# A hybrid decoder layer on eight cores: layer norm ahead of the first high halves, map outputs in banks of their own, four more weight groups in halves, first loads of x and weights alternating

## The chip, the cores and the metric

The kernel runs on one Trainium2 chip, with the same program on its 8 cores. Each core computes 128 of the 1024 positions, with no exchange between cores: what it needs of the positions before its own it computes itself (32 positions of history, so tiles of 160, 146 or 130 columns). The metric is the device time of the slowest core in microseconds (us). Engines are called by their names or as the profile has them: TensorE (PE; PEld is its weight load), VectorE (DVE), ScalarE (ACT), GpSimd (POOL) and SyncE (SP), which issues the loads.

## The reference, cut to what matters

```python
h = rmsnorm(x, norm_mix)                          # 1024 channels
proj = h @ w_in + b_in                            # conv_val | conv_gate | pool_in | gate_a | gate_b
u = causal_dwconv(conv_val * sigmoid(conv_gate))  # 31 taps per channel
ya = silu(layernorm(u)) @ conv_w_out
pooled = trailing means of pool_in over 2/4/8/16 positions - pool_in
yb = (pooled @ pool_w per group) * pool_scale
x = x + (sigmoid(gate_a) * ya + sigmoid(gate_b) * yb) @ mix_w_out
a, g = split(causal_dwconv(rmsnorm(x, norm_ffn) @ w_up))   # 2 x 2816 channels, 3 taps
x = x + (gelu(a) * g) @ w_down
out = rmsnorm(x, norm_final)
```

## The kernel before

Activations lie channels first: 8 tiles of 128 channels by the core's columns. All weights come as one stream of 124 groups of 512 KB (128 partitions by 1024 floats), in the order in which TensorE uses them, into a ring of 18 buffers (`raw`). SP issues a group's load when the group 18 places before it has been used up. A group is named by kind and number: `g`, `v` (gate and value of the convolution branch, 8 each, alternating), `b` (gate_b), `p` (pool_in), `a` (gate_a), `w` (two groups that hold the maps of the pooled branch, four outputs w0 to w3), `o` (conv_w_out), `x` (mix_w_out), `u` (up) and `d` (down). The order is g0, v0, ..., g7, v7, b0 to b7, p0 to p7, a0 to a6, two w, a7, o0 to o7, x0 to x7, and then u and d mixed. Most groups are one output tile: 8 products of 128 x 128 weights, added up in one PSUM bank.

A group is used in one of two ways. A *native* group is multiplied as it is, in fp32. A *split* group is first cut into a bf16 high half (`w_hi`, made by ScalarE, L323) and a bf16 low half (`w_lo`, the rest, made by VectorE, L497), and TensorE then does three bf16 products for each one (L751 to L753): hi by the activation's low half, hi by hi, lo by hi. The lists NATIVE and SPLIT (L65, L66) say which. Tables HI_STEP and LO_STEP (L117 to L120) say at which group of their own loop ScalarE and VectorE make the halves of a later group.

Each engine runs its own program in order, and semaphores join them. The convolution (8 channel tiles) is shared by ScalarE (12 taps, L408), POOL (19 taps, L686) and VectorE (sum over taps, L541), beside TensorE's g, v and b groups. Then comes the layer norm over channels: TensorE forms the mean with a matrix of 1/1024 (L740, ahead of p0), VectorE subtracts it (L546, at p1), ScalarE squares (L360), POOL adds eight squares up to two tiles (L698, L699), TensorE forms the variance (ahead of p5), ScalarE takes the root (L332), VectorE inverts and scales (L491, L553), and ScalarE applies swish to z (L369, at p6, p7 and a0). z's high half is made by ScalarE (L377) and its low half by VectorE (L565), for the o-groups. The pooled branch goes in parallel: ScalarE evicts p (L393), POOL forms window sums (L663 to L675), VectorE takes the difference (L523), TensorE multiplies with w, and VectorE evicts these map outputs, scaled by the gate (L559, four of them at the second w, four at a7). After each o-group VectorE multiplies by gate_a and adds the other branch (a *merge*: L590 and L592); the x-groups multiply the merged tiles `mg`. ScalarE and POOL make its halves `mg_hi`, `mg_lo` for the split x-groups (L423, L707). After each x-group VectorE adds x (L580), scales (L582) and makes a low half for the first u-groups (L586).

An output tile may start when the tile that last held its bank has been evicted. BANK_OF (L132) gives the banks in turn, modulo 6, for all outputs up to a7; o and x use banks 0 to 3. The function `evicted` names the semaphore: for a map output it is the count of L559.

At the start SP loads x in two halves, then the stream, with the parameters behind its third group. TensorE runs 13 warm-up matmuls, the mean of squares of x's first half, then g0 on x scaled by its gain, with the second half of the mean put between the two halves of g0.

Of the kernel before, what the change touches and what calls it, by code (L numbers as in the profile page):

```python
# [11 lines left out]
P = 128  # L12
# [66 lines left out]
WARM = 13  # L79
# [71 lines left out]
def build(nc, x, par_in, gain_in, stream, out):  # L151
# [9 lines left out]
    with ctx:  # L161
# [84 lines left out]
        def over_tiles(t, k):  # L246
            return t.unsqueeze(1).broadcast_to([P, k, t.shape[-1]])

        par_loaded, gain_loaded, out_stored, root_ready = sems(
            "par_loaded", "gain_loaded", "out_stored", "root_ready")  # L250
# [11 lines left out]
        ln_mean, ln_d, ln_sqd, ln_var, ln_std, ln_inv, ln_n, z_done, z_hi_done, z_lo_done = sems(  # L262
            "ln_mean", "ln_d", "ln_sqd", "ln_var", "ln_std", "ln_inv", "ln_n", "z_done", "z_hi_done", "z_lo_done")
# [29 lines left out]
        def _(sp):  # L293
            for i, (k0, k1) in enumerate(HALVES):
                a = HEAD + k0 * T if i else 0
                sp.dma_start(head_t[:, a:HEAD + k1 * T], x[:, a:HEAD + k1 * T]).then_inc(x_loaded[i], 16)

            for n in range(NGROUPS):
# [8 lines left out]
                sp.dma_start(raw_of(n), stream[n * P:(n + 1) * P, :]).then_inc(raw_loaded[n % RAW], 16)  # L307
                if n == 2:
# [8 lines left out]
        def _(act):  # L317
# [16 lines left out]

            act.wait_ge(consts, 2)
# [607 lines left out]
```

## Time and profile before

| | |
|---|---|
| times of two runs | 231.61 and 248.84 us, median 240.23 |
| profiled execution, its own time | 231.03 us |
| its span, core 0 (the slowest) | 229.2 us; all cores 227.0 to 229.2 |
| busy: PE, DVE, ACT, POOL | 215.8, 186.5, 167.3, 101.9 us |
| DMA | 67.45 MB, mean 294 GB/s, queue q1 at 88.7% of 16 engines |

The span is that of the slowest core from its first to its last instruction; the rest of the execution's time lies around it. Busy time is counted per engine, with pipelined operations overlapping, so a busy PE is not one at its peak. "Idle before" and the releaser after an arrow say how long an engine stood before an instruction and what ended that. The granted clock is the share of full speed that TensorE was given.

### The profile page before, as it was taken

What the parts mean: (1) busy time and instruction counts of PE and PEld (TensorE: products, weight loads), DVE (VectorE), ACT (ScalarE), POOL (GpSimd) and SP (SyncE); (2) the same over time, 40 slices, a digit from 0 to 9 for tenths busy, and PEclk for the clock granted to TensorE, in tenths of its full rate; (3) what the DMA queues carried; (4) which work ended last, traced back from release to release, by engine and by line L of the source; (5) the groups of instructions that cost most, each with busy time, mean ns of one, the idle gap of its engine ahead of it and who ended that gap; (6) DMA issues with size and microseconds to landing.
All of it is one profiled execution on the core that took longest, in us unless ns stands there. A gap on an engine that the chain in (4) does not pass through costs nothing.

```text
span 229.2 us, 5848 instructions; the slowest of 8 cores (227.0 to 229.2 us)
## 1 busy us (share of the span) xinstructions
PE 215.8 (94%) x2304; PEld 192.2 (84%) x2304; DVE 186.5 (81%) x267; ACT 167.3 (73%) x354; POOL 101.9 (44%) x81
## 2 busy tenths in 40 slices
PE   8899999999899999499999899999999999999990
PEld 8899999999899999499998797787787677767740
DVE  0389999999646879736898989999997997899972
ACT  5287989897269999118669698779677776786773
POOL 0028999998079910013454025632363233334320
PEclk9999999999999999679999999999999999999998
DMA  6999999999999999999999999999999999990002
GB/s 154 291 326 332 345 340 350 340 283 323 316 338 350 347 326 336 316 302 338 325 330 345 343 312 305 325 325 352 330 340 340 343 285 335 330 334 25 3 0 92
DMA packets 18746, 67.45 MB, mean 294 GB/s; under 512 B 2080, under 2 KB 2080, under 8 KB 18720
## 3 DMA queue, kind: packets, MB, share of 16 engines
q1 hardware_dynamic: 18720, 67.09, 88.7%
q8 instruction: 18, 0.29, 0.6%
q14 instruction: 8, 0.07, 0.1%
HBM read 66.56 MB, written 0.52 MB: 293 GB/s over the span
## 4 chain that ended last, share of the span: by engine, by line
PE 39%; DVE 32%; POOL 12%; issue 6%; ACT 5%; DMA 3%; SPq 0%; DVEq 0%; ACTq 0%; POOLq 0%
DVE w_lo L497 18%; POOL shared L686 12%; PE ps L748 11%; PE ps L751 7%; PE ps L753 6%; PE ps L752 6%; PE ps L765 5%; DVE shared L626 5%; DMA raw<-in_stream 3%; DVE acc L541 2%; DVE rstd L491 1%; ACT w_hi L323 1%; PE ps L740 1%; PE ps L761 1%; PE ps L763 1%
## 5 line engine op out<-in xcount | busy, mean ns | idle before, releaser
L497 DVE TENSOR_TENSOR w_lo<-raw,w_hi 128x1024 bf16<-128x1024 f32 x71 | 88.7, 1264 | 5.7 <-ACT w_hi L323 5.6
L323 ACT ACTIVATE w_hi<-raw 128x1024 bf16<-128x1024 f32 x71 | 74.2, 1047 | 2.2 <-DMA raw<-in_stream 2.2
L751 PE MATMUL ps<-h_lo,w_hi 128*128 128x130 bf16 x368 | 64.2, 220 | 2.0 <-DVE w_lo L497 1.2
L748 PE MATMUL ps<-xg,raw 128*128 128x160 f32 (+2 forms) x512 | 64.7, 289 | 0.0
L748 PEld LDWEIGHTS ps<-xg,raw 128*128 128x128 f32 x512 | 64.4, 190 | 0.0
L753 PE MATMUL ps<-h_hi,w_lo 128*128 128x130 bf16 x368 | 64.1, 219 | 0.0
L752 PE MATMUL ps<-h_hi,w_hi 128*128 128x130 bf16 x368 | 64.1, 219 | 0.0
L724 POOL TENSOR_TENSOR shared<-shared 128x128 f32<-128x128 f32 x22 | 26.5, 1202 | 57.8 <-DVE shared L626 29.9
L686 POOL TENSOR_TENSOR shared<-glu,par 128x2470 f32<-128x2470 f32 x8 | 38.2, 4816 | 16.0 <-DVE glu L531 15.8
L751 PEld LDWEIGHTS ps<-h_lo,w_hi 128*128 128x128 bf16 x368 | 35.7, 97 | 8.7 <-DVE w_lo L497 5.3
L752 PEld LDWEIGHTS ps<-h_hi,w_hi 128*128 128x128 bf16 x368 | 35.9, 98 | 3.8 <-issue 3.6
L541 DVE TENSOR_REDUCE acc<-shared 128x130 f32<-128x4030 f32 x8 | 34.8, 4349 | 1.6 <-POOL shared L686 1.5
L753 PEld LDWEIGHTS ps<-h_hi,w_lo 128*128 128x128 bf16 x368 | 35.6, 97 | 0.0
L408 ACT ACTIVATE shared<-glu,par 128x130 f32<-128x130 f32 x96 | 32.7, 514 | 3.4 <-DVE glu L531 3.3
L626 DVE SCALAR_TENSOR_TENSOR shared<-ps,par,shared 128x128 f32<-128x128 f32 x82 | 28.3, 348 | 6.2 <-ACT shared L454 4.8
L454 ACT ACTIVATE shared<-ps,par 128x128 f32<-128x128 f32 x41 | 18.4, 450 | 12.3 <-PE ps L753 12.2
L765 PE MATMUL ps<-raw,shared 128*128 128x512 f32 x48 | 23.2, 606 | 0.0
L751 PE MATMUL ps<-xg,w_hi 128*128 128x130 bf16 x88 | 17.5, 238 | 3.3 <-issue 3.3
L752 PE MATMUL ps<-xg,w_hi 128*128 128x130 bf16 x88 | 17.5, 238 | 0.0
L753 PE MATMUL ps<-xg,w_lo 128*128 128x130 bf16 x88 | 17.5, 238 | 0.0
L707 POOL TENSOR_TENSOR shared<-shared 128x130 bf16<-128x130 f32 x8 | 4.6, 575 | 25.3 <-ACT shared L423 25.3
L765 PEld LDWEIGHTS ps<-raw,shared 128*128 128x128 f32 x48 | 8.2, 190 | 5.7 <-issue 5.7
(114 smaller groups left out, 282.0 us busy)
## 6 DMA issues: line engine op xcount, KB each, us to landing
raw<-in_stream SPq DMA_DIRECT2D x124, 512.0 KB, 13.2
glu<-in_gain SPq DMA_DIRECT2D x1, 512.0 KB, 12.7
out<-sg SPq DMA_DIRECT2D x2, 256.0 KB, 2.2
head<-in_x SPq DMA_DIRECT2D x1, 352.0 KB, 3.5
par<-in_par SPq DMA_DIRECT2D x1, 328.0 KB, 9.7
head<-in_x SPq DMA_DIRECT2D x1, 320.0 KB, 5.1
```

Source lines behind the costliest of these rows:

```text
L323: act.activation(half_of(w_hi, n), raw_of(n), ACT.Copy).then_inc(hi_done, 1)
L408: act.activation(conv[m % CONV_BUFS][:, :, k], glu[:, m, k:k + N], ACT.Identity, bias=par1("conv_b", m) if k == 0 else 0.0, scale=par1("co ...
L497: vec.tensor_tensor(half_of(w_lo, m), raw_of(m), half_of(w_hi, m), ALU.subtract).then_inc(lo_done, 1)
L541: vec.tensor_reduce(acc[:, m, :], conv[m % CONV_BUFS], mybir.AxisListType.X, ALU.add).then_inc(added, 1)
L626: vec.scalar_tensor_tensor(up_conv[:, c % (2 * FR), :], u[:, k:k + OWN], par1("ffn_w", f * FTAPS + k), up_conv[:, c % (2 * FR), :], ALU.mu ...
L686: pool.tensor_tensor(conv[c % CONV_BUFS][:, :, ACT_TAPS:TAPS].rearrange("p n k -> p k n"), windows(glu[:, c, ACT_TAPS:ACT_TAPS + N], POOL_ ...
L724: pool.tensor_tensor(prod[:, p % FR, :], up_conv[:, (c - 1) % (2 * FR), :], up_conv[:, c % (2 * FR), :], ALU.mult).then_inc(prod_done, 1)
L748: return nc.tensor.matmul(dst, raw_of(n)[:, j * P:(j + 1) * P], x[0], start=start, stop=stop, skip_group_check=shared)
L751: nc.tensor.matmul(dst, hi, x_lo, start=start, stop=False, skip_group_check=shared)
L752: nc.tensor.matmul(dst, hi, x_hi, start=False, stop=False, skip_group_check=shared)
L753: return nc.tensor.matmul(dst, lo, x_hi, start=False, stop=stop, skip_group_check=shared)
L765: mm = nc.tensor.matmul(down_acc(h), x[0], half(raw_of(n), h), start=False, stop=c == FT - 1, skip_group_check=True)
```

## The change

The layer norm moves forward: the mean stands ahead of p1 instead of p0, the variance ahead of p3 instead of p5 and with four partial sums instead of two (one POOL addition less), the root, inverse and swish follow two steps earlier, and the table for the root is loaded ahead, at p0. On VectorE the layer norm's steps and the evictions of the map outputs come before the low halves of the same step. The map outputs w0 to w3 get the banks 4 to 7; the a-groups, o-groups and x-groups share banks 0 to 3, shifted by two. a0, a1, x2 and x3 become split groups. A table HI_FIRST sets the steps of the high halves of a0 to a7, x2 to x7 and u0 to u4, with the low half one step behind. At the start SP alternates halves of x and halves of the first weight group, TensorE's first half of g0 waits for the first half of the weights alone, the squares of x's second half come in two parts, ScalarE's queue loads a few bytes of each sixteenth row of the first eight groups into a tile that nothing reads (`first_rows`), SP waits for that behind its ninth group, and there are 10 warm-up matmuls instead of 13.

```diff
+MIX_NATIVE = 2
-NATIVE = [AT[kind, c] for kind in "bp" for c in range(KT)] + [AT["x", c] for c in range(KT // 2)] + [AT["a", 0], AT["a", 1], AT["u", 5]] + [AT["d", c] for c in NATIVE_DOWNS]
+NATIVE = [AT[kind, c] for kind in "bp" for c in range(KT)] + [AT["x", c] for c in range(MIX_NATIVE)] + [AT["u", 5]] + [AT["d", c] for c in NATIVE_DOWNS]
-WARM = 13
+WARM = 10
-MEAN_BEFORE = AT["p", 0]
+MEAN_BEFORE = AT["p", 1]
+ROOT_AT = AT["p", 0]
-VAR_BEFORE = AT["p", 5]
-STD_AT = AT["p", 5]
-INV_AT = AT["p", 5]
-SWISH_AT = [AT["p", 6], AT["p", 7], AT["a", 0]]
+VAR_BEFORE = AT["p", 3]
+STD_AT = AT["p", 3]
+INV_AT = AT["p", 3]
+SWISH_AT = [AT["p", 4], AT["p", 5], AT["p", 6]]
+HI_FIRST = {("a", 0): ("p", 2), ("a", 1): ("p", 3), ("a", 2): ("p", 4), ("a", 3): ("p", 5), ("a", 4): ("p", 6), ("a", 5): ("p", 7), ("a", 6): ("p", 7), ("a", 7): ("a", 0),
...
+    if GROUPS[_g] in HI_FIRST:
+        _hi = AT[HI_FIRST[GROUPS[_g]]]
+        _lo = _hi + 1
-BANK_OF = {o: i % 6 for i, o in enumerate(OUTS)}
+BANK_OF = {o: {"w": 4 + o[1], "a": (o[1] + 2) % 4}.get(o[0], i % 6) for i, o in enumerate(OUTS)}
...
-        BANK_OF[_kind, _c] = UP_BANKS[_c % len(UP_BANKS)] if _kind == "u" else _c % 4
+        BANK_OF[_kind, _c] = UP_BANKS[_c % len(UP_BANKS)] if _kind == "u" else (_c + 2) % 4
...
+                done = first_loaded if i == 0 else raw_loaded[0]
+                sp.dma_start(raw[:, k0 * P:k1 * P], stream[0:P, k0 * P:k1 * P]).then_inc(done, 16)
-            for n in range(NGROUPS):
+            for n in range(1, NGROUPS):
...
+                if n == 8:
+                    sp.wait_ge(rows_read, 16)
...
+            act.dma_start(first_rows[:, :], stream[0:8 * P:16, 0:16]).then_inc(rows_read, 16)
...
-            vec.tensor_tensor(sq[:, k0:k1, :], xs[:, k0:k1, :], xs[:, k0:k1, :], ALU.mult).then_inc(sq_v, 1)
+            for q0, q1 in QUARTERS[2:]:
+                vec.tensor_tensor(sq[:, q0:q1, :], xs[:, q0:q1, :], xs[:, q0:q1, :], ALU.mult).then_inc(sq_v, 1)
...
-                    mean(bank(VAR_BANK, 0, N), [(ln_sq[:, k, :], (sq_summed, 1)) for k in range(2)], ln_var)
-                weights_ready(n)
+                    mean(bank(VAR_BANK, 0, N), [(ln_sq[:, k, :], (sq_summed, 1)) for k in range(4)], ln_var)
+                if n == 0:
+                    pe.wait_ge(first_loaded, 16)
+                else:
+                    weights_ready(n)
```

The order of instructions shows three places that the prediction speaks of. The first is TensorE at the end of a7 (whose operands are `h_hi` and `h_lo`) and the start of o0 (its operands z_hi and z_lo are parts of `xg`). Before:

```order
L751 MATMUL ps<-h_lo,w_hi 128x130
L752 MATMUL ps<-h_hi,w_hi 128x130
L753 MATMUL ps<-h_hi,w_lo 128x130
L751 MATMUL ps<-xg,w_hi 128x130 [waits z_lo_done,yb_done,lo_done]
L752 MATMUL ps<-xg,w_hi 128x130
```

With the change:

```order
L769 MATMUL ps<-h_lo,w_hi 128x130
L770 MATMUL ps<-h_hi,w_hi 128x130
L771 MATMUL ps<-h_hi,w_lo 128x130
L769 MATMUL ps<-xg,w_hi 128x130 [waits z_lo_done,sga_done,lo_done]
L770 MATMUL ps<-xg,w_hi 128x130
```

o0 waited for `yb_done`, the evictions of the map outputs; now it waits for `sga_done`, the eviction of a4.

The second place is VectorE from the evictions of the map outputs (tile `sg` from `ps` and `par`) through the first merges (tile `shared` from `ps` and `sg`). Before:

```order
L497 TENSOR_TENSOR w_lo<-raw,w_hi 128x1024 [waits hi_done] x4
L559 SCALAR_TENSOR_TENSOR sg<-ps,par,sg 128x130 [waits sgb_done,group_done] x4
L497 TENSOR_TENSOR w_lo<-raw,w_hi 128x1024 [waits hi_done]
L559 SCALAR_TENSOR_TENSOR sg<-ps,par,sg 128x130 [waits sgb_done,group_done] x4
L497 TENSOR_TENSOR w_lo<-raw,w_hi 128x1024 [waits hi_done]
L576 TENSOR_SCALAR sg<-sg,head 128x16x2 [waits yb_done,sga_done]
L590 TENSOR_TENSOR shared<-ps,sg 128x130 [waits group_done,halo_done]
L592 TENSOR_TENSOR shared<-shared,sg 128x130 [waits ya_done]
L590 TENSOR_TENSOR shared<-ps,sg 128x130 [waits group_done]
L592 TENSOR_TENSOR shared<-shared,sg 128x130 [waits ya_done]
```

With the change:

```order
L515 TENSOR_TENSOR w_lo<-raw,w_hi 128x1024 [waits hi_done] x3
L555 SCALAR_TENSOR_TENSOR sg<-ps,par,sg 128x130 [waits sgb_done,group_done] x4
L515 TENSOR_TENSOR w_lo<-raw,w_hi 128x1024 [waits hi_done]
L555 SCALAR_TENSOR_TENSOR sg<-ps,par,sg 128x130 [waits sgb_done,group_done] x4
L515 TENSOR_TENSOR w_lo<-raw,w_hi 128x1024 [waits hi_done] x2
L595 TENSOR_SCALAR sg<-sg,head 128x16x2 [waits yb_done,sga_done]
L609 TENSOR_TENSOR shared<-ps,sg 128x130 [waits group_done,halo_done]
L611 TENSOR_TENSOR shared<-shared,sg 128x130 [waits ya_done]
L515 TENSOR_TENSOR w_lo<-raw,w_hi 128x1024 [waits hi_done]
L609 TENSOR_TENSOR shared<-ps,sg 128x130 [waits group_done]
L611 TENSOR_TENSOR shared<-shared,sg 128x130 [waits ya_done]
L515 TENSOR_TENSOR w_lo<-raw,w_hi 128x1024 [waits hi_done] x2
```

The evictions moved ahead of one low half each, and low halves of x-groups now stand between the merges of o0 to o5; before, the first ones stood ahead of the merge of o6.

The third place is ScalarE from the eviction of the first p-groups (tile `pool_in`) to the swish (tile `shared` from `acc`). Before:

```order
L323 ACTIVATE w_hi<-raw 128x1024 [waits raw_loaded1]
L393 ACTIVATE pool_in<-ps,head 128x146 [waits group_done]
L332 ACT_TABLE_LOAD
L332 ACTIVATE std<-ps,eps 128x130 [waits ln_var]
L323 ACTIVATE w_hi<-raw 128x1024 [waits raw_loaded2]
L393 ACTIVATE pool_in<-ps,head 128x146 [waits group_done]
L369 ACT_TABLE_LOAD
L369 ACTIVATE shared<-acc,par 128x130 [waits ln_n] x3
```

With the change:

```order
L336 ACTIVATE w_hi<-raw 128x1024 [waits raw_loaded14]
L411 ACTIVATE pool_in<-ps,head 128x146 [waits group_done]
L345 ACTIVATE std<-ps,eps 128x130 [waits ln_var,ln_root]
L336 ACTIVATE w_hi<-raw 128x1024 [waits raw_loaded15]
L411 ACTIVATE pool_in<-ps,head 128x146 [waits group_done]
L336 ACTIVATE w_hi<-raw 128x1024 [waits raw_loaded16]
L387 ACT_TABLE_LOAD
L387 ACTIVATE shared<-acc,par 128x130 [waits ln_n] x3
```

The root stood behind the high half of a5 and p4's eviction with a table load of its own; now it stands behind the high half of a0 and p2's eviction, without one, and seven high halves (a1 to a7) follow it ahead of a0's eviction.

## Rows read from the trace of the kernel before

**Rows 1.** Span and mean granted clock of two cores.
```profile
core 0: 229.2 us, clock 0.980
core 5: 227.0 us, clock 1.000
```

**Rows 2.** Windows, core 0: length, then busy us (count) of each engine, clock, DMA.
```profile
core 0: us, PE busy (x) PEld busy (x) DVE busy (x) ACT busy (x) POOL busy (x), PEclk, DMA share, GB/s
...
95.09:100.70 5.61, 5.61 (x53) 5.61 (x54) 1.99 (x5) 0.31 (x1) 0.43 (x1) 0.50 0.93 283
...
160.00:180.00 20.00, 19.91 (x239) 15.20 (x237) 18.60 (x31) 14.51 (x26) 8.94 (x8) 1.00 1.00 334
```

**Rows 3.** Timeline of PE, a7 to o0: start us, us, instruction, [idle before].
```profile
90.31 0.22 PE L751 MATMUL ps<-h_lo,w_hi 128*128 128x130 bf16 x1
...
91.62 0.22 PE L753 MATMUL ps<-h_hi,w_lo 128*128 128x130 bf16 x1
95.09 0.27 PE L751 MATMUL ps<-xg,w_hi 128*128 128x130 bf16 x1 [3.25 <-issue]
```

**Rows 4.** Timeline of DVE: the second four evictions of the map outputs.
```profile
93.86 1.13 DVE L559 SCALAR_TENSOR_TENSOR sg<-ps,par,sg 128x130 f32<-128x130 f32 x4
```

**Rows 5.** Timeline of PE, the head: first products of g0, groups from g1.
```profile
7.96 1.35 PE L748 MATMUL ps<-sg,raw 128*128 128x160 f32 x8 [0.74 <-DMA raw<-in_stream]
...
13.50 26.79 PE L748 MATMUL ps<-xg,raw 128*128 128x160 f32 x196
```

**Rows 6.** Timeline of SP: the issues of v1 (first of two) and of x5.
```profile
3.75 1.24 SPq L307 DMA_DIRECT2D raw<-in_stream  x2
...
82.62 0.44 SPq L307 DMA_DIRECT2D raw<-in_stream  x1
```

**Rows 7.** DMA issues around 3.7 and 82.6: count, KB each, us to landing.
```profile
raw<-in_stream SPq DMA_DIRECT2D x1, 512.0 KB, 11.2
...
raw<-in_stream SPq DMA_DIRECT2D x1, 512.0 KB, 15.1
```

**Rows 8.** The page's DMA issues: count, KB each, median us to landing.
```profile
raw<-in_stream SPq DMA_DIRECT2D x124, 512.0 KB, 13.2
...
head<-in_x SPq DMA_DIRECT2D x1, 352.0 KB, 3.5
```

**Rows 9.** Timeline of PE: the mean's last part, then p0 to p4.
```profile
59.64 0.49 PE L740 MATMUL ps<-acc,mean_w 128*128 128x130 f32 x2 [0.59 <-DVE acc L541]
59.96 10.10 PE L748 MATMUL ps<-xg,raw 128*128 128x146 f32 x80
```

**Rows 10.** Timeline of ACT: swish of three, table load, and a1's step.
```profile
75.29 1.27 ACT L369 ACTIVATE shared<-acc,par 128x130 f32<-128x130 f32 x3
...
80.52 1.28 ACT L397 ACT_TABLE_LOAD   x1
...
82.08 1.05 ACT L323 ACTIVATE w_hi<-raw 128x1024 bf16<-128x1024 f32 x1
83.03 0.41 ACT L377 ACTIVATE xg<-shared 128x260 bf16<-128x260 f32 x1
83.34 0.36 ACT L397 ACTIVATE sg<-ps,head 128x130 f32<-128x130 f32 x1
83.59 1.05 ACT L323 ACTIVATE w_hi<-raw 128x1024 bf16<-128x1024 f32 x1
```

**Rows 11.** Timeline of DVE: a merge, a low half, the next merge; the last merge.
```profile
106.11 0.29 DVE L590 TENSOR_TENSOR shared<-ps,sg 128x130 f32<-128x130 f32 x1 [0.73 <-PE ps L753]
...
106.65 1.22 DVE L497 TENSOR_TENSOR w_lo<-raw,w_hi 128x1024 bf16<-128x1024 f32 x1
107.78 0.29 DVE L590 TENSOR_TENSOR shared<-ps,sg 128x130 f32<-128x130 f32 x1
...
109.77 0.29 DVE L592 TENSOR_TENSOR shared<-shared,sg 128x130 f32<-128x130 f32 x1
```

**Rows 12.** Timeline of DVE: eviction of x0, eviction of x7.
```profile
110.67 0.29 DVE L580 TENSOR_TENSOR shared<-ps,head 128x130 f32<-128x130 f32 x1 [0.61 <-PE ps L748]
...
123.89 0.28 DVE L580 TENSOR_TENSOR shared<-ps,head 128x130 f32<-128x130 f32 x1
```

More of the change, by code:

```diff
@@ L255, in build @@
             "sq_a", "sq_v", "n1_mean", "n1_std", "n1_inv", "x_gained", "normed", "h_hi_done", "h_lo_done")
+        first_rows, rows_read = ctx.enter_context(nc.sbuf_tensor("first_rows", [8 * P // 16, 16], f32)), sem("rows_read")
         g0_scaled, v0_scaled, acc_summed, sq_summed, x1_sq_summed = sems(
@@ L518, in _ @@
             for n, (kind, c) in enumerate(GROUPS[:MIX_FROM]):
+                if n == DIFF_AT:
+                    vec.wait_ge(ln_mean, 1)
+                    for k0, k1 in HALVES:
+                        vec.tensor_tensor(acc[:, k0:k1, :], acc[:, k0:k1, :], over_tiles(bank(STAT_BANK, 0, N), k1 - k0),
+                                          ALU.subtract).then_inc(ln_d, 1)
+                if n == INV_AT:
+                    invert(N, ln_std, ln_inv)
+                    vec.wait_ge(ln_inv, 1)
+                    for k0, k1 in HALVES:
+                        vec.tensor_tensor(acc[:, k0:k1, :], acc[:, k0:k1, :], over_tiles(rstd[:, 0:N], k1 - k0), ALU.mult).then_inc(ln_n, 1)
+                if n in YB_AT:
+                    for m in range(*HALVES[YB_AT.index(n)]):
+                        vec.wait_ge(group_done, AT["w", m // (KT // 2)] + 1)
+                        vec.wait_ge(sgb_done, m + 1)
+                        vec.scalar_tensor_tensor(sgb[:, m, :], place(("w", m // 2), N, m % 2 * N), par1("scale", m),
+                                                 sgb[:, m, :], ALU.mult, ALU.mult).then_inc(yb_done, 1)
                 if n in POOLED_AT:
@@ L541, in _ @@
                         vec.tensor_reduce(acc[:, m, :], conv[m % CONV_BUFS], mybir.AxisListType.X, ALU.add).then_inc(added, 1)
-                if n == DIFF_AT:
-                    vec.wait_ge(ln_mean, 1)
-                    for k0, k1 in HALVES:
-                        vec.tensor_tensor(acc[:, k0:k1, :], acc[:, k0:k1, :], over_tiles(bank(STAT_BANK, 0, N), k1 - k0),
-                                          ALU.subtract).then_inc(ln_d, 1)
-                if n == INV_AT:
-                    invert(N, ln_std, ln_inv)
-                    vec.wait_ge(ln_inv, 1)
-                    for k0, k1 in HALVES:
-                        vec.tensor_tensor(acc[:, k0:k1, :], acc[:, k0:k1, :], over_tiles(rstd[:, 0:N], k1 - k0), ALU.mult).then_inc(ln_n, 1)
-                if n in YB_AT:
-                    for m in range(*HALVES[YB_AT.index(n)]):
-                        vec.wait_ge(group_done, AT["w", m // (KT // 2)] + 1)
-                        vec.wait_ge(sgb_done, m + 1)
-                        vec.scalar_tensor_tensor(sgb[:, m, :], place(("w", m // 2), N, m % 2 * N), par1("scale", m),
-                                                 sgb[:, m, :], ALU.mult, ALU.mult).then_inc(yb_done, 1)
                 if n in Z_AT:
@@ L697, in _ @@
                     pool.wait_ge(ln_sqd, len(HALVES))
[L698 to L699 removed]
+                    pool.tensor_tensor(ln_sq[:, 0:4, :], ln_sq[:, 0:4, :], ln_sq[:, 4:8, :], ALU.add).then_inc(sq_summed, 1)
                     pool.wait_ge(ln_mean, 1)
@@ L812, in _, with halfway @@
                     if n == 0:
+                        def halfway():
+                            mean(bank(STAT_BANK, 0, T), [(sq[:, k, :], (sq_v, (k - KT // 2) // 2 + 1)) for k in range(KT // 2, KT)], n1_mean, False)
+                            weights_ready(0)
                         output_tile(n, (kind, c), [xu], a, lambda k: (x_gained_a, k + 1) if k < KT // 2 else (x_gained, k - KT // 2 + 1),
-                                    lambda: mean(bank(STAT_BANK, 0, T), [(sq[:, k, :], (sq_v, 1)) for k in range(KT // 2, KT)], n1_mean, False))
+                                    halfway)
                         continue
@@ L821, in _ @@
                 for q in (2 * c, 2 * c + 1):
-                    pe.wait_ge(*evicted(before_in_bank((kind, q))))
+                    before = before_in_bank((kind, q))
+                    if before:
+                        pe.wait_ge(*evicted(before))
+                    else:
+                        pe.wait_ge(ln_std, 1)
+                        pe.wait_ge(ln_d, len(HALVES))
                     pe.wait_ge(pooled_done, q + 1)
```

19 lines of the change are left out of this document (11 added, 8 removed).

## The prediction

> **What bounds the kernel now.** First the cores: core 0 has the longest span, 229.2 us at a mean granted clock of 0.98, while core 5, where the clock never fell, took 227.0 [rows 1]. The profiled execution took 231.03 us by its own clock, so 1.8 us lie outside the span; it is the fast one of the case, close to the lower of the two times shown (231.61; the median of 240.23 is the mean of that one and one of 248.84, so I work from 231.03). Then the windows: in the up and down stage TensorE works 19.91 of 20 us [rows 2]. Nothing of the change lies there, so what is won ahead of it stays won if neither VectorE's low halves nor the stream come late. So I look for stretches ahead of it in which TensorE stands.
>
> There is one large one. The last a-group issues its 24 matmuls from 90.31 to 91.62, 0.057 us apart (1.36 us for such a group), and the first o-group starts at 95.09 after 3.25 us of idleness [rows 3]. The profile names only "issue". The code names more: o0 takes bank 0, whose last holder was the fourth map output, and that is released by the eighth step of L559. VectorE ran the second four of L559, which stand behind a low half, from 93.86 to 94.99, and TensorE went on 0.1 us later [rows 4]. Then comes a second price: from 95.09 to 100.70 the granted clock is 0.50, the lower of its two levels (1.2 GHz), so 5.6 us did the work of 2.8 [rows 2].
>
> **The change, part by part.** I follow the queues with durations of before.
>
> *Head.* TensorE waited for the first weights until 7.96 [rows 5]. With x and weights alternating it can do the first half of g0 and the mean before all of them are there, about 1.7 us earlier. But the fourth group (v1) was issued at 3.75 and landed 11.2 us later, at 14.9 [rows 6, 7], and TensorE reached it one group after 13.50, 16 records of 26.79/196 us, at 15.7 [rows 5]. The bytes ahead of it are the same, so I take 0.9 us; bounds 0 (x's second half comes so late that nothing is won) and 1.7. Three warm-up matmuls fewer lie in a wait for x. The 64 tiny pieces of first_rows have no row; the nearest is x's first half, 128 pieces that land 3.5 us after their issue [rows 8]. They could cost a part of x's landing; at x's own rate 64 pieces would be half of it, but they are far smaller, so I bound the cost at 0.5 us. They could also speed the first landings up, which would move the head towards its bound of 1.7. I take 0. The Trainium skill ("DMA: Bandwidth & Descriptors", Queues, rings and completion order) says that each DMA engine takes turns between the queues that have work. By it the pieces go between x's, and the sum would be up to 0.5 us more; by the rows it is 0.
>
> *Mean after p0.* The mean stood for 0.59 us on its last part, which VectorE's last reduction released [rows 9]. Behind p0 that part is old; with the pipeline's restart I take 0.8 us. The variance gets four parts for two: four records more at the 0.125 us of a p-group's record (10.10 for 80) [rows 9], so 0.45 us back. The POOL addition saved is not on TensorE's path. p7 then ends 0.9 + 0.8 - 0.45 = 1.3 us earlier, near 75.2.
>
> *The a-groups.* a0 and a1 shrink to 1.36 each from 1.8 (a p-group's 2.0 for 146 columns, in proportion for 130 [rows 9]): 0.9 us. What is late next is ScalarE. The deviation is now had behind p2: p1 starts near 60.3, two groups of 2.0 [rows 9] and 0.9 of variance make 65.2. From there ScalarE has the deviation (0.4), seven high halves at 0.95, five evictions at 0.25, eight swishes (three take 1.27), two table loads of 1.28, one part of z and a0's eviction (0.4 each) [rows 10], with 0.7 us of waiting for p3: 15.7 us less 0.2 of overlap, so a0 is evicted at 80.7. All a-groups now share four banks, and a4 wants a0's. It could start at 75.2 + 4 x 1.36 = 80.6, and then a5 and a6 follow ScalarE's step of 1.51 us [rows 10]: 0.4 us lost. a7 ends near 90.05 (before 91.85).
>
> *Own banks.* o0's bank is long free, so TensorE starts o0 at 90.05, 5.0 us earlier. This does not all stay: VectorE sets the pace. Its queue from the second part of z (released by ScalarE at 82.0) to the last merge holds 14 low halves, 3 parts of z, a pooled part, 8 map evictions, the halo, and 8 merges. The o-stage before shows 1.13 for a low half and 0.54 for the two operations of a merge (106.11 to 106.65 to 107.78) [rows 11]; two fours of L559 take 2.2 [rows 4], and the five short ones I put at L590's 0.3 each, 1.5. That is 15.8 + 4.3 + 2.2 + 1.5 = 23.8 us; with 0.3 of short waits for ScalarE it ends near 106.1, where before the last merge ended at 110.06 [rows 11]: 3.9 us earlier. Seen from TensorE: o5 to o7 and x0 wait for merges, about 0.2, 1.4, 0.4 and 2.5 us, where before it stood 3.25 in one piece and then ran at half clock.
>
> *Queue order.* The low halves of x2 to x7 now stand in VectorE's queue ahead of the merges of o1 to o5, and each waits for a high half, which waits for the stream. x5 was issued at 82.62 and landed 15.1 us later, at 97.7 [rows 6, 7]; its high half is ready at 98.7 and VectorE wants it at about 100.3. I cost this wait at nothing, with 1.6 us of cover.
>
> *The x-stage.* Before, VectorE went from 110.67 to 123.89 without rest [rows 12], seven low halves among it. Five are left there, two move ahead: 2.3 us less. TensorE (x1 at 1.8, then groups of 1.36 with 0.2 for x1's transpose) takes nearly as long, so I take 2.2. x2 and x3 as halves save TensorE 0.9 us, which this hides.
>
> Sum: 3.9 + 2.2 = 6.1 us, the earlier terms being inside the 3.9. 231.03 - 6.1 = 224.9. With head 0 to 1.7 and ScalarE's stretch uncertain by 1 us, that case spans 223 to 226.4.
>
> **Rivals.**
>
> *The clock falls again.* Between 97 and 107 TensorE has work for some 6 of 10 us. Core 0 had a stretch at 0.50 after its gap, core 5 with the same gap had none; they differ by 2.2 us [rows 1]. While VectorE sets the pace a low clock is partly hidden, but if it lasts into the x-stage I price it at 2.2: 227.1. Against it: no single wait is as long as 3.25 us. The Trainium skill ("TensorE: Matmul & The Clock Gate", Part 1) says that the clock falls after an idle stretch and that 1.2 GHz is the default state; by it shorter pauses would keep 2.4 GHz, and the sum stays.
>
> *ScalarE and VectorE are later than I count.* If a table load or the low halves beside POOL's window sums push ScalarE's or VectorE's chain by 2 us, the bank wait is gone and a wait for merges stands in its place: 227. For it: VectorE's queue holds 23.8 us of work almost without a pause, and a us lost anywhere in it is lost at the end.
>
> *The head brings nothing* (that part does not do what it says): 225.8.
>
> *The first rows help the stream*, or ScalarE has more room: 223.
>
> *Slower: the stream is late.* SP now waits for first_rows after its ninth group, and the stream runs full from start to end, so what it loses there it never makes up. Every high half in the o-stage would move, with ScalarE, VectorE and the banks behind it. Up to 1.6 us are covered; beyond 1.6 + 6.1 = 7.7 us of lateness the kernel is slower than before, at 12.3 by 2%, or 236. Against it: half of the stream's groups land 13.2 us or more after their issue [rows 8], so SP can stand about as long before the queues run dry.
>
> **How the numbers follow.** My forecast (223 to 226.4) 0.55, with the head's rival in it; a still faster one 0.10; clock 0.12; chains late 0.18; stream late 0.05. Over 2% (what a measurement here can tell from no change) means below 226.4: 0.55 + 0.10, and a little of the others, 0.67. Within 2%: 0.28. Slower by more: 0.05. The range leaves out the stream case and the ends of the fastest and of the late chains: 222.3 to 229.
>
> **What would show it.** Right: o0 starts within 0.2 us of a7's end; TensorE has no wait in the mean; a0 to a3 run as 24 matmuls of 0.057; VectorE busy without rest from z to the last merge, near 106; low halves x2 to x7 not waiting for DMA; the page shows no 0.5 stretch near 95. Wrong: ScalarE or VectorE standing for the stream between 90 and 103; a4 to a6 more than 1 us late; u0 less than 4 us earlier; or the stream's lead used up in the last third.

## The result, and the profile after

| | before | changed |
|---|---|---|
| median of the runs | 231.58 us (10 runs) | 227.99 us (11 runs) |
| ratio | | 0.986, 95% interval 0.983 to 0.989 |
| profiled execution, its own time | 231.03 us | 228.51 us |
| its longest span | 229.2 us (core 0) | 225.7 us (core 1) |

Some executions are disturbed, some cores of a die at a lower clock throughout; ratios and the times below leave them out. The change wins 1.4%, within 2%. The forecast was 224.9 us, 2.7% less than the profiled execution of before; the time lies in the upper part of the range, and the class is the one that had 0.28.

The spans of the cores that [rows 1] showed, after the change:

```profile
core 0: 225.1 us, clock 0.996
core 1: 225.7 us, clock 0.993
...
core 5: 225.1 us, clock 0.996
```

No core has a long stretch at the lower clock any more. Core 5, whose clock had not fallen before either, has won 1.9 us only, core 0 4.1 us. By this comparison about half of what core 0 won is the clock that did not fall.

The two places at which [rows 3] showed the wait, timeline of PE, core 0:

```profile
91.20 0.22 PE L771 MATMUL ps<-h_hi,w_lo 128*128 128x130 bf16 x1
91.26 0.22 PE L769 MATMUL ps<-xg,w_hi 128*128 128x130 bf16 x1
```

The last matmul of a7 and the first of o0 are 0.06 us apart; the 3.25 us of [rows 3] are gone. What took their place shows in the window from there to x0 (columns as in [rows 2]):

```profile
92.00:107.80 15.80, 13.45 (x200) 12.43 (x198) 14.95 (x30) 9.14 (x16) 5.89 (x7) 1.00 0.99 317
```

TensorE works 13.45 of 15.8 us, VectorE 14.95. VectorE sets the pace, and the timeline of DVE says with what: from the second part of z to the last merge (L609 and L611 are a merge, L515 is a low half):

```profile
83.02 0.43 DVE L584 TENSOR_TENSOR xg<-shared,xg 128x260 bf16<-128x260 f32 x1 [0.36 <-ACT xg L395]
...
95.86 0.29 DVE L609 TENSOR_TENSOR shared<-ps,sg 128x130 f32<-128x130 f32 x1
96.19 0.30 DVE L611 TENSOR_TENSOR shared<-shared,sg 128x130 f32<-128x130 f32 x1
96.40 1.22 DVE L515 TENSOR_TENSOR w_lo<-raw,w_hi 128x1024 bf16<-128x1024 f32 x1
97.53 0.29 DVE L609 TENSOR_TENSOR shared<-ps,sg 128x130 f32<-128x130 f32 x1
97.86 0.29 DVE L611 TENSOR_TENSOR shared<-shared,sg 128x130 f32<-128x130 f32 x1
98.07 2.59 DVE L515 TENSOR_TENSOR w_lo<-raw,w_hi 128x1024 bf16<-128x1024 f32 x2
100.58 0.28 DVE L609 TENSOR_TENSOR shared<-ps,sg 128x130 f32<-128x130 f32 x1
...
106.96 0.29 DVE L611 TENSOR_TENSOR shared<-shared,sg 128x130 f32<-128x130 f32 x1
```

The merges of o1 to o5 stand one by one behind low halves of x2 to x7. o2 was ready at 95.5, its merge runs at 100.6. Before, only the last two of the eight merges had a low half ahead of them.

In the head TensorE waits for other things than in [rows 5]: on core 0 for the squares of x's second half, which landed at 8.2 us instead of 6.3, on core 5 for the weights of v1. First core 0, then core 5:

```profile
8.80 1.35 PE L758 MATMUL ps<-shared,mean_w 128*128 128x160 f32 x8 [0.82 <-DVE shared L522]
```

```profile
15.85 1.35 PE L766 MATMUL ps<-xg,raw 128*128 128x160 f32 x8 [0.83 <-DMA raw<-in_stream]
```

The load of v1 was issued at 3.75 and took 11.2 us [rows 6, 7]. Now, core 0 (timeline of SP, then the DMA issues of that moment):

```profile
4.31 1.41 SPq L318 DMA_DIRECT2D raw<-in_stream  x2
```

```profile
raw<-in_stream SPq DMA_DIRECT2D x1, 512.0 KB, 11.2
```

It is issued 0.56 us later, behind one load more, takes as long, and lands at 15.5.

In the a-stage TensorE waits for ScalarE's eviction of a0, which comes behind a table load (timelines of ACT and of PE, core 0):

```profile
80.07 1.28 ACT L415 ACT_TABLE_LOAD   x1
81.37 0.37 ACT L415 ACTIVATE sg<-ps,head 128x130 f32<-128x130 f32 x1
```

```profile
81.88 0.22 PE L769 MATMUL ps<-h_lo,w_hi 128*128 128x130 bf16 x1 [0.44 <-ACT sg L415]
```

### The profile page after: what moved, and what is told of

The parts are those of the page before. It is cut to its first block, busy times and chain, and to the rows that moved or that the text cites. A ratio compares the mean times of both kernels' runs of the same rounds, so it can differ in the third digit from the quotient of the medians.

```text
span 224.9 us, 5918 instructions; the slowest of 8 cores (224.6 to 225.7 us)
## 1 busy us (share of the span) xinstructions
PE 212.4 (94%) x2326; PEld 188.1 (84%) x2334; DVE 191.4 (85%) x272; ACT 171.0 (76%) x359; POOL 101.9 (45%) x80
## 4 chain that ended last, share of the span: by engine, by line
PE 53%; DVE 29%; ACT 10%; DMA 4%; issue 2%; SPq 1%; ACTq 0%; DVEq 0%
PE ps L766 28%; DVE w_lo L515 18%; PE ps L783 6%; PE ps L769 6%; DVE shared L645 5%; PE ps L771 5%; PE ps L770 5%; DMA raw<-in_stream 4%; ACT w_hi L336 3%; ACT shared L387 1%; PE ps L780 1%; PE ps L781 1%; DVE sg L555 1%; ACT shared L472 1%; PE ps L758 1%
## 5 line engine op out<-in xcount | busy, mean ns | idle before, releaser
L515 DVE TENSOR_TENSOR w_lo<-raw,w_hi 128x1024 bf16<-128x1024 f32 x75 | 94.1, 1272 | 1.0 <-ACT w_hi L336 1.0
L336 ACT ACTIVATE w_hi<-raw 128x1024 bf16<-128x1024 f32 x75 | 78.3, 1048 | 4.6 <-DMA raw<-in_stream 4.4
L769 PE MATMUL ps<-h_lo,w_hi 128*128 128x130 bf16 x384 | 67.1, 220 | 2.4 <-DVE w_lo L515 1.2
L770 PE MATMUL ps<-h_hi,w_hi 128*128 128x130 bf16 x384 | 67.0, 219 | 0.0
L771 PE MATMUL ps<-h_hi,w_lo 128*128 128x130 bf16 x384 | 67.0, 219 | 0.0
L766 PE MATMUL ps<-xg,raw 128*128 128x160 f32 (+2 forms) x480 | 61.1, 290 | 0.0
L766 PEld LDWEIGHTS ps<-xg,raw 128*128 128x128 f32 x480 | 60.8, 190 | 0.0
L705 POOL TENSOR_TENSOR shared<-glu,par 128x2470 f32<-128x2470 f32 x8 | 38.1, 4820 | 14.9 <-DVE glu L569 14.9
L770 PEld LDWEIGHTS ps<-h_hi,w_hi 128*128 128x128 bf16 x384 | 37.5, 98 | 3.8 <-issue 3.6
L472 ACT ACTIVATE shared<-ps,par 128x128 f32<-128x128 f32 x41 | 18.4, 450 | 12.2 <-PE ps L771 12.2
L769 PE MATMUL ps<-xg,w_hi 128*128 128x130 bf16 x88 | 15.2, 220 | 1.3 <-DVE shared L609 1.2
L771 PE MATMUL ps<-xg,w_lo 128*128 128x130 bf16 x88 | 15.2, 219 | 0.0
L770 PE MATMUL ps<-xg,w_hi 128*128 128x130 bf16 x88 | 15.2, 219 | 0.0
## 6 DMA issues: line engine op xcount, KB each, us to landing
glu<-in_gain SPq DMA_DIRECT2D x1, 512.0 KB, 13.9
```

What stands on the lines that cost most here:

```text
L336: act.activation(half_of(w_hi, n), raw_of(n), ACT.Copy).then_inc(hi_done, 1)
L515: vec.tensor_tensor(half_of(w_lo, m), raw_of(m), half_of(w_hi, m), ALU.subtract).then_inc(lo_done, 1)
L705: pool.tensor_tensor(conv[c % CONV_BUFS][:, :, ACT_TAPS:TAPS].rearrange("p n k -> p k n"), windows(glu[:, c, ACT_TAPS:ACT_TAPS + N], POOL_ ...
L766: return nc.tensor.matmul(dst, raw_of(n)[:, j * P:(j + 1) * P], x[0], start=start, stop=stop, skip_group_check=shared)
L769: nc.tensor.matmul(dst, hi, x_lo, start=start, stop=False, skip_group_check=shared)
L770: nc.tensor.matmul(dst, hi, x_hi, start=False, stop=False, skip_group_check=shared)
```

## The experiments

The runs were taken on three chips, at different times (medians of the kernel before beside them: 231.2 to 231.7 us), so each has its own ratio to runs of the kernel before. The second table shows when a group's last matmul was done in the profiled execution, as the mean over eight cores (banks alone: cores 0 to 3). Differences of 0.2 us in it can't be read: the change's own v1 stands at 18.0 in one execution and at 17.8 in the other.

| run | what it is | ratio (95%) | median, us |
|---|---|---|---|
| e5 | the change once more | 0.985 (0.983 to 0.988) | 227.92 |
| e4 | before + banks alone | 0.978 (0.975 to 0.981) | 226.28 |
| e12 | change, old banks | 0.985 (0.981 to 0.988) | 228.30 |
| e6 | change, x2 x3 native | 0.987 (0.984 to 0.989) | 228.28 |
| e7 | change, o6 o7 native | 0.983 (0.981 to 0.986) | 227.51 |
| e8 | change, a0 a1 x2 x3 native | 0.986 (0.983 to 0.989) | 227.96 |
| e9 | change, old order of halves | 0.980 (0.977 to 0.983) | 227.05 |
| e10 | e9 + a0 a1 x2 x3 native | 0.973 (0.970 to 0.976) | 225.49 |
| e11 | e10 + parameters later | 0.975 (0.972 to 0.979) | 225.88 |
| e14 | e10 + x7 native | 0.973 (0.971 to 0.976) | 224.77 |
| e13 | e10 with the old head | 0.976 (0.974 to 0.979) | 225.75 |
| e1 | change, old head | 0.989 (0.986 to 0.992) | 228.92 |
| e2 | change, no first_rows | 0.988 (0.985 to 0.992) | 228.51 |
| e3 | change, parameters later | 0.987 (0.984 to 0.990) | 228.45 |

| end of | v1 | a7 | o0 | x0 | u0 | d21 |
|---|---|---|---|---|---|---|
| before | 18.1 | 92.0 | 97.7 | 109.8 | 125.8 | 223.1 |
| change | 18.0 | 91.5 | 92.9 | 107.9 | 122.5 | 219.7 |
| e4 banks alone | 18.5 | 92.4 | 93.8 | 105.6 | 121.6 | 218.9 |
| e12 old banks | 18.0 | 90.5 | 95.6 | 108.3 | 122.8 | 220.0 |
| e8 four native | 17.6 | 91.1 | 92.5 | 107.3 | 122.3 | 219.6 |
| e9 old order | 17.5 | 91.0 | 92.3 | 105.3 | 121.3 | 218.6 |
| e10 old order, native | 17.8 | 91.3 | 92.7 | 104.2 | 120.2 | 217.5 |
| e13 e10, old head | 18.4 | 91.9 | 93.2 | 104.9 | 120.9 | 218.2 |
| e14 e10, x7 native | 18.0 | 91.5 | 92.8 | 104.5 | 119.9 | 217.3 |

**The banks alone (e4).** On the kernel before:

```diff
-BANK_OF = {o: i % 6 for i, o in enumerate(OUTS)}
+BANK_OF = {o: {"w": 4 + o[1], "a": (o[1] + 2) % 4}.get(o[0], i % 6) for i, o in enumerate(OUTS)}
...
-        BANK_OF[_kind, _c] = UP_BANKS[_c % len(UP_BANKS)] if _kind == "u" else _c % 4
+        BANK_OF[_kind, _c] = UP_BANKS[_c % len(UP_BANKS)] if _kind == "u" else (_c + 2) % 4
...
-                    pe.wait_ge(*evicted(before_in_bank((kind, q))))
+                    before = before_in_bank((kind, q))
+                    if before:
+                        pe.wait_ge(*evicted(before))
+                    else:
+                        pe.wait_ge(ln_std, 1)
+                        pe.wait_ge(ln_d, len(HALVES))
```

The last part, which the change has too, is for the banks 6 and 7: no output was in them before, but the layer norm's variance and mean were.

> The kernel before with one part of the change: w0 to w3 in the banks 4 to 7 and a, o and x in banks 0 to 3, shifted by two; nothing else. Theory: VectorE sets the pace from z to the last merge, and the four added low halves (a0, a1, x2, x3, 1.13 to 1.25 us each) take back most of what the banks win. Then the banks alone start o0 at a7's end (near 92), keep the clock at 1.00, bring x0's end from 108.4 (core 5, whose clock did not fall) to 105 to 106, and since the slowest core loses its stretch at half clock too, the time is 226 to 228, no worse than the whole change (ratio 0.975 to 0.986). Rival, the prediction's sum: the banks need the earlier layer norm and the new order, and alone they leave TensorE waiting for the merges: 229 to 231 (ratio 0.99 to 1.0).

Two lines of bank numbers win 2.2%, more than the whole change with its 1.4%; the two intervals don't touch. The window from a7's end to x0's, core 0 (same columns), and the merges in it (L590 and L592 there):

```profile
92.20:105.30 13.10, 12.89 (x211) 12.72 (x208) 11.16 (x29) 6.46 (x14) 4.98 (x8) 1.00 1.01 312
```

```profile
96.64 0.29 DVE L590 TENSOR_TENSOR shared<-ps,sg 128x130 f32<-128x130 f32 x1
96.96 0.30 DVE L592 TENSOR_TENSOR shared<-shared,sg 128x130 f32<-128x130 f32 x1
97.17 0.28 DVE L590 TENSOR_TENSOR shared<-ps,sg 128x130 f32<-128x130 f32 x1
...
99.04 0.29 DVE L590 TENSOR_TENSOR shared<-ps,sg 128x130 f32<-128x130 f32 x1 [0.19 <-PE ps L753]
...
100.40 0.29 DVE L590 TENSOR_TENSOR shared<-ps,sg 128x130 f32<-128x130 f32 x1 [0.74 <-PE ps L753]
```

From o4 on VectorE waits for TensorE here (0.19 and 0.74 us ahead of merges), not the other way about, and TensorE works 12.89 of 13.1 us. So the rest of the change takes back a part of what its banks win.

**The banks taken out of the change (e12).** The same two lines, undone.

> The changed kernel with the banks of the kernel before (all outputs in turn modulo 6, o and x in banks 0 to 3 not shifted); all else as in the change. Theory: since the merges' order and the low halves set x0 in the change, the banks hardly matter there: o0 starts 1.9 us later, when the second four of the map outputs are evicted (93.4 instead of 91.4), but x0 ends within 0.5 us of the change (107.4 to 108.9) unless the clock falls in that gap; 228 to 229.2 (ratio 0.984 to 0.991). Rival, the prediction's own term: the banks are worth 3 to 5 us in the changed kernel too: 231 to 233 (ratio 0.997 to 1.006).

The ratio is the change's own. TensorE stands 2.98 us ahead of o0 again (core 1, timeline of PE). VectorE's queue is the same, and its last merge (timeline of DVE) begins at 106.97 on core 1, where the change's began at 106.96 on core 0; on both p7 had ended at 76.0.

```profile
93.52 0.22 PE L769 MATMUL ps<-xg,w_hi 128*128 128x130 bf16 x1 [2.98 <-issue]
```

```profile
106.97 0.29 DVE L611 TENSOR_TENSOR shared<-shared,sg 128x130 f32<-128x130 f32 x1
```

The granted clock fell behind this pause on five cores and not on the other three (window 95 to 101, core 0: 0.72). From p7's end to x0's the three took 31.8 to 32.2 us, the cores of the change 31.8 to 32.0, the five 32.0 to 33.6. So the pause by itself costs next to nothing here, and the lower clock up to 1.8 us on single cores; in the ratio neither shows.

```profile
95.00:101.00 6.00, 6.00 (x78) 6.00 (x79) 5.40 (x9) 3.93 (x5) 0.64 (x1) 0.72 0.99 298
```

**Fewer low halves alone (e6, e7, e8).** The change with x2 and x3 native (MIX_NATIVE 4), with o6 and o7 native, and with all four added groups native (e6 has the first of these edits alone, e8 all three):

```diff
-MIX_NATIVE = 2
+MIX_NATIVE = 4
...
-... + [AT["u", 5]] + ...
+... + [AT["a", 0], AT["a", 1], AT["u", 5]] + ...
...
-                        act.wait_ge(group_done, AT["p", 7] + 1)
+                        act.wait_ge(group_done, AT["a", 1] + 1)
```

e7 alone has this (native o-groups are multiplied with z):

```diff
+... + [AT["o", c] for c in (6, 7)] + [AT["u", 5]] + ...
...
-                    output_tile(n, (kind, c), (z_hi, z_lo), 0, ...)
+                    output_tile(n, (kind, c), (z_hi, z_lo) if n in NTH_SPLIT else [z], 0, ...)
```

> The changed kernel with x2 and x3 native again, everything else as it is. Theory: VectorE sets the pace from z's second part to x0, so two low halves less there (1.14 us each with what follows) start x0 2.3 us earlier (its end from 107.5 to 108.5 down to 105.2 to 106.2); in the x-stage TensorE sets the pace and pays 0.43 us for each of x2 and x3, so 1.4 us are left: time 226.5 (ratio 0.977 to 0.983). Rival: TensorE is the bound and halves pay wherever they stand: 0.9 us slower than the change, 228.9 (ratio 0.988 to 0.992).

> The changed kernel with o6 and o7 native (multiplied with z in fp32), everything else as it is, x2 and x3 still in halves. Theory: again two low halves less on VectorE ahead of the merges, but the 0.43 us that each costs TensorE falls into the 3.7 us in which TensorE waits for merges at o6, o7 and x0; x0 ends 2.0 to 2.4 us earlier and the x-stage is as long as in the change, so all of it arrives: time 225.8 (ratio 0.973 to 0.980). Rival: a native group holds its buffer of the stream until TensorE is through (102 instead of 95), SP's issues come 7 us later and the high halves of u wait for the stream: 227 to 229 (ratio 0.982 to 0.990).

> The changed kernel with all four added groups (a0, a1, x2, x3) native again, as before; z's high half then waits for a1's end, as before. The earlier layer norm, the new head, the banks and the order of the halves stay. Theory: a0 and a1 in halves bring nothing, as a4 waits for ScalarE anyhow (0.9 us lost there) and VectorE's chain starts with z's second part, which ScalarE sets; so the time is that of the kernel with x2 and x3 alone native, within 0.4 us: 226.5 (ratio 0.976 to 0.983), and the change without its four added halves is as good as the banks alone (0.978). Rival: a0 and a1 in halves are worth their 0.9 us on TensorE, 227.4 (ratio 0.981 to 0.986).

My theory at that point, that the count of low halves sets the pace, fell for the most part. Two low halves less should have brought 1.4 to 2.2 us; e6 and e8 brought nothing and e7 0.2%, inside the intervals. e8's waits, core 5, 92 to 108 us (who waited for whom: us, times, longest):

```profile
ACT w_hi L336 <- DMA raw<-in_stream: 7.6, 2, 6.4
DVE w_lo L515 <- ACT w_hi L336: 3.2, 2, 2.5
```

```profile
98.71 1.23 DVE L515 TENSOR_TENSOR w_lo<-raw,w_hi 128x1024 bf16<-128x1024 f32 x1 [2.50 <-ACT w_hi L336]
99.86 0.29 DVE L609 TENSOR_TENSOR shared<-ps,sg 128x130 f32<-128x130 f32 x1
```

VectorE was relieved and then stood: its next instruction was the low half of x4, which waited for ScalarE's high half, which waited for the stream. The merge behind it needed none of them. Between a7's end and x0's VectorE waited for high halves for 1.5 us in e6, 1.5 in e7 and 1.9 in e8, on the mean of eight cores, and in the change for none. So the order was the second theory: with it VectorE either works on halves that are not yet needed (the change) or waits for them (e8).

**The order alone (e9), and order and halves together (e10).** The rows of x2 to x7 and u0 to u4 taken out of the table; e10 with the native groups of e8 too:

```diff
-HI_FIRST = {("a", 0): ("p", 2), ..., ("a", 7): ("a", 0),
-            ("x", 2): ("o", 0), ("x", 3): ("o", 1), ..., ("x", 7): ("o", 4),
-            ("u", 0): ("o", 7), ("u", 1): ("x", 0), ..., ("u", 4): ("x", 3)}
+HI_FIRST = {("a", 0): ("p", 2), ..., ("a", 7): ("a", 0)}
```

> The changed kernel with the entries of x2 to x7 and u0 to u4 taken out of HI_FIRST, so that their halves are made at the steps of the kernel before's rule (low halves of x2 to x5 at o4 to o7, x6 and x7 at x0 and x1); all else as in the change, with x2 and x3 in halves. New theory: in the change the merges stand in VectorE's queue behind low halves that wait for the stream (x4 to x7 land at 94 to 101 us), so the stream sets the pace of the merges; it is the order that takes back what the banks win. With the old order the merges of o0 to o3 follow one another from 96, x0 ends near 105.4 to 106.4 (107.4 to 108.5 in the change), two us earlier, of which the x-stage with seven low halves instead of five gives back 1.5 to 2: time 226.5 to 228 (ratio 0.978 to 0.985). Rival: the count of low halves alone matters: x0 and the end as in the change, 228 (0.984 to 0.987).

> The run before with a0, a1, x2 and x3 native too: what is left of the change is the head, the earlier layer norm, the order of its steps on VectorE, the halves of the a-groups and the banks. New theory: order and added halves together take back what the banks win. Then TensorE runs from a7 through o7 with no wait over 0.8 us, x0 ends at 104.0 to 104.9 (104.4 to 105.8 with the banks alone), and the earlier mean is seen at last: 225.4 (ratio 0.971 to 0.978). Rival: the four halves and the order have nothing to do with it and the early layer norm or the head costs what the banks win: 227 to 228 (ratio 0.981 to 0.987).

Both came out as the second theory said, but for one point: e9's expectation let the stream set the pace of the merges in the change, and there VectorE waits for no high half. In the change it is the work on the halves itself that keeps the merges waiting; the stream comes in when that work is taken out (e6 to e8). The old order brings x0 2.6 us earlier (0.5 of it stood at a7 already) and gives 1.4 back in the x-stage (u0 1.2 us earlier). With the native groups as well, x0 is 3.7 us earlier than in the change, and TensorE has no pause from o0 to the x-stage (window 92 to 107.8, core 0, which had 13.45 of 15.8 in the change):

```profile
92.00:107.80 15.80, 15.80 (x231) 15.80 (x229) 13.86 (x34) 8.86 (x18) 5.97 (x9) 1.00 1.00 310
```

e10 beats both kernels: 0.973 of the kernel before, 0.987 of the change. What the earlier layer norm is worth by itself no run shows. The nearest are e13 below (banks, layer norm and the order of its steps, with the old head) and e4 (banks alone): 0.976 and 0.978, with intervals that overlap.

**The head (e1, e2, e3, e11, e13).** e1 and e13 take the head of before back (in the change, and in e10, where TensorE sets the pace as far as x0); e2 leaves out first_rows and SP's wait for it, which no output needs; e3 and e11 (on e10) issue the parameters one group later. The core of the three edits, in this order:

```diff
-                done = first_loaded if i == 0 else raw_loaded[0]
-                sp.dma_start(raw[:, k0 * P:k1 * P], stream[0:P, k0 * P:k1 * P]).then_inc(done, 16)
-            for n in range(1, NGROUPS):
+            for n in range(NGROUPS):
...
-            act.dma_start(first_rows[:, :], stream[0:8 * P:16, 0:16]).then_inc(rows_read, 16)
-                if n == 8:
-                    sp.wait_ge(rows_read, 16)
...
-                if n == 2:
+                if n == 3:
                     sp.dma_start(par[:, :], par_in).then_inc(par_loaded, 16)
```

> The changed kernel with the head of the kernel before: both halves of x first, the first weights in one load, one square over x's second half, 13 warm-up matmuls, no first_rows and no wait for them. Theory: the new head brings TensorE nothing, since v1 lands at 14.7 to 15.9 us in the changed kernel against 13.9 to 14.9 before and TensorE reaches it at about that time; v1 ends at 17.5 to 18.5 on all cores as in both kernels, and the time is within 0.3 us of the changed kernel's 227.99 (ratio to the kernel before 0.984 to 0.988). Rival, the term of the prediction: the head is worth 0.9 us, the time is near 228.9 (ratio 0.989 to 0.991).

> The run e10_old_order_native with the head of the kernel before. There TensorE is the bound from the head to x0, so this is the place where the head would show its worth. Theory: v1's landing holds TensorE in either head, the new one brings 0.25 us at v1 (18.0 against 18.3, means of eight cores), and the time rises by 0 to 0.4 us: 225.5 to 225.9 (ratio 0.971 to 0.977). Rival, the prediction's term of 0.9 us: 226.4 (ratio 0.976 to 0.981).

> The changed kernel without the load of first_rows and without SP's wait for it; the rest of the new head stands. Theory A: the small pieces cost nothing and v1 lands late because its load is issued 0.56 us later, behind one load more: v1 lands at 14.7 to 15.9 as in the changed kernel, time within 0.3 us of 227.99. Theory B: the small pieces hold the first loads up: x's second half lands before 7.2 us on the fast cores (7.2 to 8.3 now), v1 up to 0.6 us earlier, time 0.3 to 0.6 us less. Theory C: they help the stream: v1 lands later than 15.9 or TensorE waits longer, time 0.3 us or more above.

> The changed kernel with the load of the parameters (328 KB) behind the fourth group instead of behind the third. Theory: v1's landing is what holds TensorE in the head; v1 lands about 0.9 us earlier (13.9 to 15.0), and on the cores whose g0 ended before 11.0 v1 ends 0.4 to 0.9 us earlier (near 17.2), on cores 0 and 1, whose g0 ended at 11.3 and 11.8, by 0 to 0.2. What is won at v1 arrives at the end of d21 unless the convolution, which needs the parameters, becomes late: it has about 1 us of slack at the mean. Time 227.2 to 227.8. Rival: something else holds v1, and its end and the time do not move; second rival: the convolution is late and TensorE stands at the mean ahead of p1, time 228 to 229.

> The run before with the load of the parameters behind the fourth group. Theory: v1 ends 0.4 us earlier as in e3_par_behind_v1, and now TensorE is the bound as far as x0, so that it arrives: 225.0 (ratio 0.969 to 0.976). Rival: it is lost again in a wait of the a-stage or the x-stage: as the run before, within 0.2 us.

Mean landing of v1 over the cores: 14.6 us in both kernels with the old head (before, e13), 15.4 in the change, 15.2 in e2, 13.9 in e3, 14.1 in e11. With the old head TensorE reached v1 1.4 us after it had landed (v1's end of 18.1 less its 2.17 us), with the new one 0.5 us. So v1's load holds the new head, though not alone. In the change's first execution v1 takes 2.36 to 3.27 us on six of the eight cores; in e3, where it landed 1.5 us earlier, it takes its 2.17 on all, and ended at 17.6, 0.2 to 0.4 us earlier than in the change's two executions. What is left there are waits of 0.1 to 0.9 us for v0's weights, on seven cores. In the time e3's gain doesn't show (0.987), and in e11 it was not even seen at v1, which ended at 17.8 as in e10; there g1 was late already (15.6 on the mean, 15.3 in e10), behind waits of up to 1.1 us for v0's weights. first_rows makes no difference that these runs can tell (theory A of e2). e13 gives the head its best case: v1 0.55 us and d21 0.7 us earlier with the new head, 0.4% in ratio, with intervals that meet. The time lies where the theory had it and the ratio where both ranges meet, so the two are told apart at v1: there the head is worth more than the theory's 0.25 and less than the prediction's 0.9. In e1 the ratio moved by 0.3%, inside the intervals, and d21 by 0.1 to 0.3 us against the change's two executions: in the change the head's gain hardly arrives.

**The x-stage (e14).** e10 with x7 native too.

```diff
-... [AT["x", c] for c in range(MIX_NATIVE)] ...
+... [AT["x", c] for c in (0, 1, 2, 3, 7)] ...
```

> The run e10_old_order_native with x7 native too. Theory: in its x-stage VectorE is the bound (seven low halves; it evicts x7 1.1 us after TensorE is through), as in the kernel before; one low half less takes that 1.1 away, x7 native costs TensorE 0.43, u0 ends 0.5 to 0.8 us earlier: 224.8 (ratio 0.968 to 0.975). Rival: the term of 2.2 us for the x-stage was wrong because TensorE or ScalarE (a table load ahead of u0) is its bound: 0.2 to 0.5 us slower, 225.8 (ratio 0.973 to 0.979).

From x0's to u0's end 16.0 us in e10, 15.4 in e14: the 0.6 us that VectorE's lateness at x7 was to bring. VectorE waits for TensorE at x7 (0.15 us, core 1) where it came 1.1 us late:

```profile
116.31 0.29 DVE L597 TENSOR_TENSOR shared<-ps,head 128x130 f32<-128x130 f32 x1 [0.15 <-PE ps L764]
```

As x0 itself ended 0.3 us later in this execution, d21 gains 0.2 us, and the ratio is e10's. The mechanism is shown in the stage, a gain in the time is not.

**The change once more (e5).**

> The changed kernel itself once more, beside the next three, so that they are compared with it on one chip. Every theory: 227.99 us as at first, ratio to the kernel before 0.983 to 0.989.

## Why the prediction missed

Step by step, core 0, against the prediction's sum of 6.1 us:

- *Head, 0.9:* wrong, and the step that failed first; it brought 0.06 us at v1 (0.12 on the mean). Two steps failed. "The bytes ahead of it are the same" carried v1's landing of 14.9 over: the bytes were the same, but the load was issued 0.56 us later and landed 0.6 us later on core 0, 0.8 on the mean. And nothing was taken off for x's second half, the prediction's own reason for its bound of 0. On core 0 this was the larger part: TensorE stood 0.82 us for its squares, g0 ended only 0.25 us earlier, and v1 lost the other 0.19. On the mean of eight cores g0 did end 0.8 us earlier, and the weights of v0 and v1 took 0.3 and 0.4 of it back. The rival "the head brings nothing" happened here.
- *Mean, 0.8, and variance, 0.45:* right; p1 was 0.85 us better off than v1, and the variance cost 0.44 net. p7 ended at 76.0 instead of 75.2, which is the head's 0.85.
- *a-groups:* a0 and a1 gave their 0.86. a0 was evicted at 81.7 instead of 80.7 (0.85 of that the head), and a4 to a6 lost 0.9 instead of 0.4 us. This is hidden, since VectorE sets the pace.
- *Own banks:* o0 starts at a7's end, and the clock stays up: right.
- *VectorE's chain, 23.8 and 0.3 of waits:* right in size. From z's second part at 83.02 to the last merge at 107.25 it took 24.2 us, without a wait in it. It began 1.0 us late, by the head and by 0.15 of ScalarE. The last merge came 2.8 us earlier than in [rows 11] instead of 3.9.
- *Queue order, nothing:* as a wait this was right on core 0. As a cost it was not seen. The low halves of x2 to x7 were in the 23.8, and I asked whether they wait, not what they keep waiting. The runs price it: order and added halves together cost 2.9 us (0.985 against 0.973).
- *x-stage, 2.2:* mis-sized; 1.5 from x0's end to u0's, and 0.1 more as far as d21. With two low halves less the bound moved to TensorE, as e14 shows from the other side; a group with its transpose took 1.64 us there, not the 1.56 that I took (1.36 and 0.2). VectorE's eviction of x7, which came without a wait before [rows 12], now waits for TensorE:

```profile
119.17 0.29 DVE L599 TENSOR_TENSOR shared<-ps,head 128x130 f32<-128x130 f32 x1 [0.53 <-PE ps L771]
```

That makes 4.5 us on core 0 at d21. The forecast of 224.9 and the execution's 228.5 differ by 3.6: 1.6 from these terms, 0.4 behind d21, 0.6 because another core, core 1, is now the slowest, and 1.0 outside the spans, where this execution spent 2.8 us and the one before 1.8. That last one I held constant without a reason. On the mean it is 1.8 us for the kernel before (46 runs) and 2.5 for the change (16 runs: 2.6 in the first ten, 2.3 in e5), 2.0 for e10, 1.8 for e4, e13 and e14. What makes it was not settled; first_rows does not (3.1 in the three such runs of e2, without it).

The rivals: the clock did not fall, the stream was not late enough to slow the kernel. "ScalarE and VectorE late by 2 us" gave 227, and its point stood, that a microsecond lost ahead of VectorE's chain is lost at the end; the loss was 1.0 us, and it came from the head, not from a table load or POOL. So that its 227 lies nearest, beside the clock rival's 227.1, is luck: most of the rest came from terms that neither named.

What the sum could not tell is that it was a sum of opposites. It set one total against VectorE's work, and so credited the banks with 3.9 us. e12 shows that in the change the banks bring nothing that the ratio can tell, and e4 that alone they bring more than the change: with the banks free VectorE became the bound, and the four added halves (two of them in the chain) and the order then put more of its work ahead of the merges.

The Trainium skill ("TensorE: Matmul & The Clock Gate", Part 1) says that an idle stretch takes the clock back to its lower state. e12 agrees with that on five cores and shows that a pause of 3.0 us need not do it: three cores with the same pause kept 1.00. The Trainium skill ("DMA: Bandwidth & Descriptors", Queues, rings and completion order) says that each DMA engine takes turns between the queues that have work; by it I had named up to 0.5 us for first_rows, and e2 shows no such cost.

## What to carry over

When a wait goes, look at which engine becomes the bound, and price the other parts of the change on that engine: a group in halves saved TensorE 0.43 us and cost VectorE 1.14, good only as long as VectorE has time. In an engine's queue ask of each instruction that is moved ahead not only whether it waits but who waits behind it; work that is needed later belongs behind work that TensorE is waiting for. And a load's landing can't be carried over just because the bytes ahead of it stay: here it came 0.8 us later, on the mean. Whether the later issue or the smaller pieces ahead did that was not separated.

## What the runs showed of the hardware that I had not expected

The stretch at the lower clock falls on other cores from run to run. In the 46 timed runs of the kernel before, cores with a mean clock of 1.00 had a span of 226.9 us (50 core spans), of 0.99 228.4 (251), of 0.98 229.5 (67). The time is that of the slowest of eight such draws. A pause that costs one core nothing costs the kernel nearly its worst case, and to remove it is worth more than the mean shows: with the banks alone (e4) the mean span of the cores fell by 4.4 us, from 228.3 to 223.9, and the longest of eight by 5.1, from 229.6 to 224.4. For the whole change it is 3.6 and 4.3.
